# Attention's steps placed by a build-time list scheduler, with GpSimd scaling the differential heads' rows

**Profile.** One profiled execution on the slowest core, in us unless ns is written; L12 is line 12 of the kernel. 1 busy time (PEld: TensorE's weight loads), 2 busy tenths in 40 slices (PEclk: granted clock), 3 DMA queues, 4 the chain that ended last, 5 costly groups with the idle time before them and its releaser, 6 DMA issues.

```text
span 2928.3 us, 58171 instructions; the slowest of 8 cores (2896.2 to 2928.3 us)
## 1 busy us (share of the span) xinstructions
PE 2674.1 (91%) x19130; PEld 1529.8 (52%) x19360; DVE 1524.7 (52%) x3002; ACT 1440.1 (49%) x2910; POOL 190.6 (7%) x230
## 2 busy tenths in 40 slices
PE   4799899888899999999989889989988999999998
PEld 2465566666544444444445666666664444444444
DVE  4676777677533743233226776777783347112212
ACT  5455677677622755135224566777775237111111
POOL 0000000100011011001000000001000100210100
PEclk8878999999899999999996998999999999999999
DMA  7110111301153599456411110113023428773632
GB/s 156 12 12 21 16 17 17 38 6 17 30 62 33 177 190 151 98 105 108 87 60 12 31 17 5 14 16 38 6 31 55 44 57 235 109 108 103 84 46 94
DMA packets 229000, 184.08 MB, mean 63 GB/s; under 512 B 107818, under 2 KB 198444, under 8 KB 228716
## 3 DMA queue, kind: packets, MB, share of 16 engines
q0 software_dynamic: 199712, 87.05, 24.6%
q1 hardware_dynamic: 29004, 93.29, 10.1%
HBM read 233.52 MB, written 33.55 MB: 91 GB/s over the span
## 4 chain that ended last, share of the span: by engine, by line
PE 75%; DVE 10%; issue 7%; ACT 4%; DMA 3%; DVEq 0%; SPq 0%; ACTq 0%
PE ps L764 20%; PE ps L777 10%; PE ps L680 8%; PE ps L709 8%; PE ps L642 7%; PE ps L593 6%; DVE pmax L1057 5%; PE ps L617 5%; PE ps L726 4%; PE ps L649 3%; DMA qk<-mrow 1%; DMA xin<-x 1%; ACT pbf L836 1%; DVE tst L925 1%; PE ps L596 1%
## 5 line engine op out<-in xcount | busy, mean ns | idle before, releaser
L1057 DVE TENSOR_REDUCE pmax<-ps 128x1 f32<-128x512 f32 (+3 forms) x1280 | 756.5, 608 | 321.8 <-PE ps L680 206.6
L836 ACT ACTIVATE pbf<-ps 128x512 bf16<-128x512 f32 (+1 forms) x1152 | 643.4, 573 | 355.2 <-PE ps L593 239.0
L764 PE MATMUL ps<-reg,wgu 128*128 128x512 bf16 x2756 | 608.5, 379 | 3.2
L680 PE MATMUL ps<-qk,qk 80*128 80x512 bf16 (+3 forms) x1280 | 467.5, 368 | 66.2 <-DVE pmax L1057 33.3
L593 PE MATMUL ps<-qk,qk 82*128 82x256 bf16 (+1 forms) x2304 | 472.8, 282 | 9.1 <-DMA qk<-mrow 8.8
L764 PEld LDWEIGHTS ps<-reg,wgu 128*128 128x128 bf16 x2816 | 274.5, 98 | 326.6
L617 PE MATMUL ps<-vv,pbf 128*128 128x65 bf16 (+1 forms) x4352 | 398.5, 213 | 26.6 <-ACT pbf L836 17.5
L617 PEld LDWEIGHTS ps<-vv,pbf 128*128 128x128 bf16 x4352 | 318.4, 102 | 73.8 <-issue 39.4
L1117 DVE TENSOR_TENSOR actT<-ps,sg 128x512 bf16<-128x512 f32 x176 | 121.7, 691 | 402.8 <-PE ps L764 388.4
L642 PE MATMUL ps<-reg,wsl 128*128 128x512 bf16 x928 | 289.3, 399 | 34.0 <-DVE pmax L1057 14.4
L777 PE MATMUL ps<-Wd,actT 128*128 128x512 bf16 x1380 | 303.1, 379 | 6.1 <-DVE actT L1117 4.6
(11 more groups left out here) (103 smaller groups left out, 2438.2 us busy)
## 6 DMA issues: line engine op xcount, KB each, us to landing
xin<-x SPq DMA_DIRECT2D x58, 512.0 KB, 4.6
wgu<-w_gate POOLq DMA_DIRECT2D x44, 512.0 KB, 7.1
wgu<-w_up POOLq DMA_DIRECT2D x44, 512.0 KB, 8.9
x1s<-tst SPq DMA_DIRECT2D x32, 512.0 KB, 3.2
xin<-x1s SPq DMA_DIRECT2D x32, 512.0 KB, 4.2
y<-tst SPq DMA_DIRECT2D x32, 512.0 KB, 2.9
wsl<-w_in POOLq DMA_DIRECT2D x48, 256.0 KB, 6.6
Wd<-w_down POOLq DMA_DIRECT2D x22, 512.0 KB, 10.8
```

The source lines that it names most:

```text
L680: ins = e.matmul(ps[:, bank, 0:k1 - 512 * pc], lhsT=q[0:80, b * 128:(b + 1) * 128], rhs=kx[0:80, 512 * pc:k1], start=True, stop=not diagonal)
L764: ins = e.matmul(ps[:, b0 + up, :], lhsT=wg[:, kc, w0:w0 + 128], rhs=h2T[:, kc, cs], start=(kc == 0), stop=(kc == 7))
L836: e.activation(out=PBF[us % NPB][:, 0:w], in_=ps[:, us % 3, 0:w], func=AF.Exp).then_inc(s_exp, 1)
L1057: e.tensor_reduce(out=pmax[a][:, b, pc:pc + 1], in_=ps[:, bank, 0:nk], axis=AX.X, op=ALU.max).then_inc(s_edve, 1)
```

**Old kernel.**

| what | value |
|---|---|
| device time, 3 runs | 2938.29 us median (2923.99 to 3283.14) |
| the profiled execution | 2929.88 us, its span 2928.3 us (cores 2896.2 to 2928.3) |
| TensorE busy | 2674.1 us, 91% |
| VectorE busy | 1524.7 us, 52% |
| ScalarE busy | 1440.1 us, 49% |
| GpSimd busy | 190.6 us, 7% |
| attention of the first sequence | about 129 to 805 us, of the second about 1541 to 2223 us |
| mean granted TensorE clock, 8 cores | 0.959 to 0.967 |

**Computes.**

```python
def reference(x, ...):
    h = rms_norm(x, norm_mix_pre_g)
    proj = h @ w_in                       # 8 MoBA heads of 64, 4 differential heads (q1,q2,k1,k2 of 64, v of 128), 2 gates
    # MoBA: each query sees its own block of 256 keys (causal) and the 3 past blocks with the largest q . mean(k)
    ya = moba_attention(mq, mk, mv, moba_slopes)
    # differential: a = softmax(q1 k1) - lam * softmax(q2 k2), causal, ALiBi bias; yb = a @ v
    yb = diff_attention(dq[:, :, 0], dq[:, :, 1], dk[:, :, 0], dk[:, :, 1], dv, lam, diff_slopes)
    yb = rms_norm(yb, diff_subln_g, SUBLN_EPS) * (1.0 - lam_init)
    merged = sigmoid(ga) * (ya @ w_branch_a) + sigmoid(gb) * (yb @ w_branch_b)
    x = x + rms_norm(merged @ w_out, norm_mix_post_g)
    h = rms_norm(x, norm_ffn_pre_g)
    f = (silu(h @ w_gate) * (h @ w_up)) @ w_down
    return x + rms_norm(f, norm_ffn_post_g)
```

**Patch.** number_passes and the hand-placed order go. A class Model holds durations for each step (written in the source by its author) and one clock each for TensorE, ScalarE, VectorE and GpSimd. schedule keeps one queue for the attention units and one each for projections, guard passes, gate passes, "mt" and "yt"; at every turn it takes, of the steps whose inputs and PSUM bank the model has ready, the one that is most overdue by stage_plan. A fill step may go up to 5 units early. The steps that stood between the first sequence stage and the first unit (guard passes of group 0, projections of group 1) are now placed among the units too. Semaphores still guard every input. "fc" leaves VectorE: GpSimd multiplies a chunk's 256 columns by the gain into dYG and then by the row scales into YG, two instructions in place of VectorE's two, and the merge weights' transfers are issued two groups earlier in GpSimd's program.

```diff
@@ -148,8 +148,7 @@
             plan += [((3.3 if g <= 4 else 6.3), ("yt", g - 1, 3, 0, 0))]
     if s < 8:
         qk = [st for c in range(4) for kind in "qk" for st in proj(kind, s, c)]
-        if s >= 2:
-            plan += spread(qk, 0.5, 35.5)
+        plan += spread(qk, 0.5, 35.5)
         plan += spread([st for c in range(4) for st in proj("v", s, c)], 35.6, 69.0)
         plan += spread(guard(s, 0, range(8)), 36.0, 47.0) + spread(guard(s, 0, range(8, 16)), 47.0, 71.5)
         plan += [(48.0, ("nm", s, 0, 0, 0)), (49.6, ("mt", s, 0, 0, 0))]
         out += [("fill", st) for kind in "qkv" for st in proj(kind, 0, c)]
-    rest = [st for st in guard(0, 0, range(8, 16))]
-    tail = [("ks", 0, 0, 0, 0), ("nm", 0, 0, 0, 0), ("gi", 0, 0, 2, 0), ("gi", 0, 0, 3, 0), ("mt", 0, 0, 0, 0)]
-    tail += [("gi", 0, 1, 2, 0), ("gm", 0, 0, 2, 0), ("gm", 0, 0, 3, 0), ("gi", 0, 1, 3, 0)]
-    tail += [st for c in range(2) for st in proj("qk"[c], 1, 0)]
-    nxt = [st for c in range(1, 4) for kind in "qk" for st in proj(kind, 1, c)]
-    for i, st in enumerate(rest):
-        tail.append(st)
-        if i in (5, 8):
-            tail.append(("gm", 0, 1, 2 + (i > 5), 0))
-        tail += nxt[24 * i // 28:24 * (i + 1) // 28]
-    return out + [("fill", st) for st in tail] + [("lam", 0)]
+    return out
+def first_plan():
+    at = [-40 + i for i in range(40)]
+    plan = [(at[0], ("ks", 0, 0, 0, 0)), (at[0], ("nm", 0, 0, 0, 0)), (at[1], ("mt", 0, 0, 0, 0))]
+    plan += [(at[2 + 3 * i], ("gi", 0, i // 2, 2 + i % 2, 0)) for i in range(4)]
+    plan += [(at[4 + 3 * i], ("gm", 0, i // 2, 2 + i % 2, 0)) for i in range(4)]
+    plan += spread(guard(0, 0, range(8, 16)), at[2], at[39])
+    return sorted(plan, key=lambda p: p[0])
-def sequence_order():
-    out = first_stage()
-    out += [("qk", u) for u in range(AHEAD)]
+def attention_order():
+    out = [("qk", u) for u in range(AHEAD)]
     due = []
-    for g in range(8):
-        fill = stage_plan(g + 1)
-        for i in range(72):
-            u = 72 * g + i
-            if u + AHEAD < NU:
-                out.append(("qk", u + AHEAD))
-            out.append(("pv", u))
-            out += [(kind, ch) for at, kind, ch in due if at <= u]
-            due = [d for d in due if d[0] > u]
-            if UNITS[u].last:
-                ch = UNITS[u].ch
-                due.append((u + 1, "fin", ch))
-                if g >= 4 and UNITS[u].mp == 1:
-                    due += [(u + 2, "fb", ch), (u + 4, "fc", ch)]
-                due.sort(key=lambda d: d[0])
-            while fill and fill[0][0] < i + 1:
-                out.append(("fill", fill.pop(0)[1]))
-        assert not fill
+    for u in range(NU):
+        if u + AHEAD < NU:
+            out.append(("qk", u + AHEAD))
+        out.append(("pv", u))
+        out += [(kind, ch) for at, kind, ch in due if at <= u]
+        due = [d for d in due if d[0] > u]
+        if UNITS[u].last:
+            ch = UNITS[u].ch
+            due.append((u + 1, "fin", ch))
+            if ch // 16 >= 4 and UNITS[u].mp == 1:
+                due += [(u + 2, "fb", ch), (u + 4, "fc", ch)]
+            due.sort(key=lambda d: d[0])
     return out + [(kind, ch) for _, kind, ch in due]
-ORDER = sequence_order()
...
-def number_passes():
...
+def columns(n):
+    return 0.006 + 0.000415 * n
+class Model:
+    SEM, TO_PSUM = 0.10, 0.27
+    def __init__(self):
+        self.order, self.table, self.count = [], {}, {"act": 0, "dve": 0}
+        self.pe, self.busy = 0.0, {"act": 0.0, "dve": 0.0, "pool": 0.0}
+        self.done = {}
+        self.free, self.holder = {5: 0.0, 6: 0.0, 7: 0.0}, {5: None, 6: None, 7: None}
+    def needs(self, kind, what):
         if kind == "qk":
-            pe += 0.22
-            busy["act"] = max(busy["act"], pe + 0.1) + 0.6
+            u = UNITS[what]
+            out = [("exp", what - 3)] if what >= 3 else []
+            return out + ([("rows", u.g, u.mp, u.c // 4)] if u.c in (0, 4) and u.n == 0 else [])
+        if kind == "pv":
+            u = UNITS[what]
+            out = [("exp", what)] + ([("fin", u.ch - 2)] if u.first and u.ch >= 2 else [])
+            return out + ([("v", u.g, 3, 0, 0)] if what % 72 == 0 else [])
+        if kind != "fill":
+            return []
+        pk, g, a, b, pc = what
...
+        if pk == "yt":
+            return [("fin" if g < 4 else "fc", 16 * g + 9 + 2 * a)]
+        return []
+    def opens(self, kind, what):
+        return kind == "fill" and what[0] in PASS_PARTS and (PASS_PARTS[what[0]] == 1 or what[3] == 0)
+    def start(self, kind, what):
+        t = self.pe
+        for key in self.needs(kind, what):
+            if key not in self.done:
+                return None
+            t = max(t, self.done[key])
+        return max(t, min(self.free.values())) if self.opens(kind, what) else t
+    def after(self, eng, t, dur):
+        self.busy[eng] = max(self.busy[eng], t) + dur
+        return self.busy[eng] + self.SEM
+    def place(self, kind, what):
+        self.order.append((kind, what))
+        done = self.done
+        t = self.start(kind, what)
+        if kind == "qk":
+            u = UNITS[what]
+            self.pe = t + sum(columns(nq) + (columns(128) if u.last else 0) for _, _, nq in u.parts)
+            done["qk", what] = self.pe
+            done["exp", what] = self.after("act", max(self.pe + self.TO_PSUM, done.get(("pv", what - NPB), 0.0)),
+                                           0.2 + 0.00078 * u.width)
         elif kind == "pv":
-            pe += 0.2
+            u = UNITS[what]
+            tiles = sum(2 - q0 // 128 for _, q0, _ in u.parts)
+            self.pe = t + tiles * columns(65 if u.g < 4 else 129)
+            done["pv", what] = self.pe
+        elif kind == "fin":
+            dur = 0.54 if what < 64 else 0.6 if what % 16 < 8 else 1.05
+            done["fin", what] = self.after("dve", done["pv", CHUNK_END[what] - 1] + self.TO_PSUM, dur)
+        elif kind == "fb":
+            done["fb", what] = self.after("act", done["fin", what], 1.57)
+        elif kind == "fc":
+            done["fc", what] = self.after("pool", done["fb", what], 1.0)
...
+            if self.opens(kind, what):
+                bank = min(self.free, key=lambda i: self.free[i])
+                self.table[key] = Pass(eng, bank, self.holder[bank])
+                self.holder[bank] = key
+                self.free[bank] = 1e9
+            n = self.table[key]
+            width = min(512, 128 * (b + 1) - 512 * pc) if pk == "gr" else 512
+            diagonal = columns(128) if pk == "gr" and pc == b // 4 else 0
+            self.pe = t + {"q": 2 * columns(512), "k": 2 * columns(512), "v": 4 * columns(128), "ks": 0.7,
+                           "gi": columns(512), "gm": 2 * columns(256), "gr": columns(width) + diagonal,
+                           "mt": columns(128), "yt": 4 * columns(128)}[pk]
+            if PASS_PARTS[pk] == 1 or b == PASS_PARTS[pk] - 1:
+                self.count[eng] += 1
+                n.number = self.count[eng]
+                dur = {"q": 1.19, "k": 1.19, "v": 0.6, "mt": 0.27, "yt": 0.6, "gr": 0.155 + 0.00105 * width,
+                       "ks": 0.3}.get(pk, 0.69)
+                done[key] = self.free[n.bank] = self.after(eng, self.pe + self.TO_PSUM, dur)
+                if pk == "ks":
+                    done[key] = self.after(eng, 0.0, 0.55)
+                if pk == "mt":
+                    done["rows", g, a, b] = done[key] + 3.6
+EARLY = 5
+def schedule():
+    m = Model()
+    for kind, what in first_stage():
+        m.place(kind, what)
+    queues = {}
+    for s in range(9):
+        for at, st in (stage_plan(s) if s else first_plan()):
+            name = {"q": "proj", "k": "proj", "v": "proj", "gr": "guard", "nm": "guard", "ks": "gate", "gi": "gate",
+                    "gm": "gate"}.get(st[0], st[0])
+            queues.setdefault(name, []).append((72 * max(0, s - 1) + at, ("fill", st)))
+    m.order.append(("lam", 0))
+    main = attention_order()
+    i = 0
+    while True:
+        while main and main[0][0] in ("fin", "fb", "fc"):
+            m.place(*main.pop(0))
+        if not main and not any(queues.values()):
+            break
+        found = []
+        for name, queue in queues.items():
+            while queue and queue[0][1][1][0] == "nm" and queue[0][0] <= i + EARLY:
+                m.place(*queue.pop(0)[1])
+            if queue and queue[0][0] <= i + EARLY:
+                t = m.start(*queue[0][1])
+                if t is not None:
+                    found.append((t, queue[0][0] - i, name))
+        t = m.start(*main[0]) if main else None
+        if t is not None:
+            found.append((t, 0.0, "main"))
+        now = [f for f in found if f[0] <= m.pe + 0.03]
+        name = min(now, key=lambda f: f[1])[2] if now else min(found)[2]
+        if name == "main":
+            kind, what = main.pop(0)
+            if kind == "pv":
+                i += 1
+            m.place(kind, what)
+        else:
```

(95 more changed lines are left out.)

**Forecast.** Attention was taken as bound by TensorE's instruction order, not one full engine. The sum was 2938 - 80 (idle time) - 10 (clock) + 5 (GpSimd's lateness), near 2850 us, 8 times in 10 between 2785 and 2915 us.

**After the run.** The edit saved 4.0% of the run time.

The changed kernel takes 2818.94 us (median; 2936.96 us for the kernel before beside it, 2938.29 us in its first three runs). The ratio is 0.9601, 95% interval 0.955 to 0.9652: 4.0% faster. In some executions one die of the chip was held at a lower clock; ratios leave these out, and for two experiments that had mostly such executions the other times are given one by one.

What follows compares the result with a forecast made beforehand.

Steps and rivals of the forecast that it cites:

- small waits for banks that VectorE has yet to empty: In attention, TensorE idles in small pieces: guard passes held by a bank (83 waits, 33 us), projections likewise (14 us).
- Half of the idle time, about 80 us: In four attention stretches TensorE idles 157 us; placing ready units there was to win back half, about 80 us.
- The clock, about 10 us: Denser work in attention was to lift the granted clock one or two hundredths over 1,020 us, about 10 us gained.
- Moving the scaling off VectorE, 0 to 5 us and off the path: Moving "fc" takes 39 us of work from VectorE, which has room in attention's second half; gain 0 to 5 us.
- GpSimd's slower results holding the transposes, about 5 us against: GpSimd's two passes may come later than VectorE's two of 346 ns; "yt" transposes can wait, about 5 us lost.
- Placing the steps ahead of the first unit among the units: Guard and projection steps ahead of attention's first unit get units to share their time with; no size of its own.

**Why the prediction was right, and why two of its terms were not.**

The prediction was 2850 us (2785 to 2915), a gain of 88 us; measured were 2818.94 us, a gain of 118 us. The direction, the mechanism and the range held. The gain is a third larger because of one term of the sum that was mis-sized and one part of the change that was judged wrongly. By parts, the new order with VectorE still scaling took 2854 us beside 2929 for the kernel before, a gain of 75 us where the prediction had 90 for the order; moving the scaling on top of that is worth the other 35 to 42 us, where the prediction had 0 to 5. Idle time, clock and hidden stalls, below, divide the same gain in another way, by where TensorE's time went.

**The main cause.** The kernel is faster because the new order seldom lets TensorE, which walks one list in its order, reach a pass before its PSUM bank has been emptied. With the scheduler intact but free banks no longer a condition for its choice, the kernel takes 2919 us against 2928 for the one before, so 0.3% is left of 4.0%, and the guard passes wait 67.2 us for VectorE's row maxima in place of 18.0 us; TensorE's whole idle time in attention is 187 us in place of 104. With due dates alone, the most overdue step taken whether ready or not, it takes 2929 us, ratio 1.0001. Of the 4.0%, the order by itself gives 2.6%; the rest comes only when GpSimd also takes the scaling from VectorE, which without the new order gives 0.2%. The prediction named this mechanism: small waits for banks that VectorE has yet to empty.

**Half of the idle time, about 80 us: about right.** The prediction took half of 157 us of idle TensorE, read from four stretches that leave out parts of attention and include some of the merge. Over the whole of both attentions idle time fell from 171 to 104 us, by 67.

**The clock, about 10 us: too small, the term that was mis-sized.** The prediction gave one or two hundredths of clock. The granted clock in the attentions rose from 0.92 and 0.93 to 0.95 and 0.96, three hundredths. An estimate of what the clock took is TensorE's busy time times what the clock lacks: 627 x 0.08 + 639 x 0.07 = 95 us before, 598 x 0.05 + 605 x 0.04 = 54 us after, so some 40 us (the clock has two digits, which leaves about 12 us either way). It is not a gain by itself: with banks ignored the clock was 0.94 and 0.95, and the kernel still took 2919 us, as idle time was 187 us.

**Stalls inside "busy": left out.** The 67 us of idle time and some 40 us of clock make about 107 of attention's 131 us. At the full clock 128x512 matmuls start 0.21 us apart (48 in 10 us), while the record of one lasts 0.38 us, so up to 0.17 us of a stall shows as busy. The trace lists 304 waits of TensorE's in the two attentions before and 190 after; 114 fewer at up to 0.17 us are up to 19 us by this estimate. That this accounts for the rest was not measured.

**Moving the scaling off VectorE, 0 to 5 us and off the path: wrong in the new order, the step that failed.** In the old order it was right: GpSimd's scaling alone gives a ratio of 0.9983, its interval up to 1.0004. In the new order, putting it back on VectorE costs 35 us against the change's 2819 (2854 us, measured a single time) or 42 us by the ratios to the kernel before. The differential groups are 38 us longer, and TensorE's guard passes wait 34 to 35 us for row maxima on every core in place of 18. Making the scheduler's model book the step on VectorE left it at 2857.64 us, ratio 0.976, with the differential groups 43 us longer than in the change. So once the order is dense, the scaling on VectorE is on the path. How much of this is its 39 us of work and how much its waits for ScalarE's row scales, in which VectorE can empty no bank, was not separated. A part's worth was read from the old order's slack, which the other part of the same change used up.

**GpSimd's slower results holding the transposes, about 5 us against: not seen.** GpSimd's two instructions took 725 and 612 ns per chunk, more than the model's 1.0 us for both, and no wait of TensorE's for them is listed.

**Placing the steps ahead of the first unit among the units: no gain.** The prediction counted it among the ways to fill time, without a number. With the steps ahead of the first unit left in their old place, the kernel takes 2805.57 us, ratio 0.9583, no slower than the full change (0.9601).

**What to carry to other kernels.**

When an engine that walks a fixed list shares a few buffers with engines that empty them, a build-time list scheduler can earn its time by knowing when a buffer comes free: due dates alone were worth nothing here (ratio 1.0001), and with the inputs' readiness 0.3%. How exact the model's durations must be was not tested. Size such a change from idle time, the low-clock time that goes with it, and the stalls that pipelined matmuls hide, and do not price two parts of one change from the old slack: what is off the path in a loose order (0.2%) can be on it in a dense one (some 38 us in the groups concerned). Then test the parts one by one, as one of them may be worth nothing.

**What the runs showed of the hardware.**

**The low clock stayed on in busy stretches.** The kernel before, from the end of the first projections into group 1 of the first sequence (start:end, length, then PE, PEld, DVE, ACT and POOL busy, granted clock, DMA share, GB/s):

```profile
96.00:105.00 9.00, 7.21 (x21) 2.65 (x23) 4.39 (x9) 1.45 (x3) 2.18 (x3) 0.65 0.88 75
105.00:129.00 24.00, 19.91 (x92) 7.59 (x93) 17.86 (x30) 7.11 (x12) 0.00 (x0) 0.99 0.06 6
129.00:171.00 42.00, 40.41 (x304) 27.28 (x302) 28.05 (x67) 22.87 (x43) 0.00 (x0) 0.54 0.01 2
171.00:260.00 89.00, 79.07 (x825) 54.80 (x830) 62.20 (x146) 56.20 (x103) 2.63 (x3) 0.95 0.17 26
260.00:279.00 19.00, 16.50 (x116) 11.03 (x113) 11.29 (x24) 5.96 (x11) 0.00 (x0) 0.56 0.01 2
```

From 129 to 171 us TensorE is busy 40.4 of 42 us and is granted 0.54 of full speed, that is 1.2 GHz for nearly all of it; in the 24 us before it was 0.99, with 4 us of idle time. The fall came right after TensorE had waited 1.25 us, until 131.1 us, for an exponential. The Trainium skill ("TensorE: Matmul & The Clock Gate", "What's actually happening") says that the low clock is the default and that activity releases it. The mean clock agrees in direction, higher in the denser kernel; but here the low level stayed for some 39 us (0.46 x 42 us / 0.5) in which the records have the engine busy.

**A clock of 0.81 in full activity, on two cores of a die.** The changed kernel's last stretch, and under it the kernel before's, from the end of the merge on:

```profile
2255.30:2807.50 552.20, 535.26 (x2464) 242.17 (x2512) 168.12 (x206) 149.16 (x302) 43.02 (x51) 0.97 0.54 109
```

```profile
2387.00:2928.30 541.30, 522.81 (x2463) 239.89 (x2511) 168.06 (x206) 149.15 (x302) 43.05 (x51) 0.99 0.55 111
```

It is 11 us longer on the slowest core (core 2), for the same work. Ten microseconds near the end of the changed kernel, on core 1 and then on core 2:

```profile
2690.00:2700.00 10.00, 10.00 (x48) 4.55 (x47) 1.93 (x3) 1.79 (x3) 1.75 (x2) 1.00 0.59 76
...
2690.00:2700.00 10.00, 9.91 (x38) 4.13 (x38) 1.38 (x2) 1.79 (x3) 0.00 (x0) 0.81 0.01 2
```

Cores 2 and 3 were granted 0.81 there, cores 0 and 1 of the same die 1.00, with all of them busy; from 2680 to 2790 us the means were 0.87 on cores 2 and 3 and 0.97 and 1.00 on the other two. The Trainium skill ("TensorE: Matmul & The Clock Gate", "Seeing it yourself") tells of a limiter that takes a whole die to 13/16 of the clock, 0.81. The value agrees; that it takes the whole die does not fit these rows, and there the measurement decides. What set it off in this run was not tried.

**GpSimd did not slow VectorE.** The Trainium skill ("SBUF — State Buffer", "Reading the diagram" under "SBUF: two separate sides") says that the two share a port pair which an instruction of either can hold as a whole, VectorE's only in some forms, such as one with two SBUF inputs. Here VectorE's row maxima, which read PSUM, took 608 ns before and 607 ns after in the mean, and its updates of dY, which read one tensor in PSUM and one in SBUF, 351 ns in both. So no slowing shows, but neither form reads two SBUF tensors, so this does not test what the skill says of such forms.
